# Head norms of the first mixer placed one weight unit later on VectorE

**Trace summary.** How to read it: one execution, slowest core, us unless ns; L and a number is a source line. 1 busy time by engine, 2 the same in 40 slices (tenths; PEclk the granted TensorE clock), 3 DMA queues, 4 the chain that set the end, 5 groups by cost and what they waited for, 6 DMA issues and landing times.

```text
span 1717.9 us, 29738 instructions
## 1 busy us (share of the span) xinstructions
PE 1665.8 (97%) x12092; PEld 1550.8 (90%) x12092; DVE 1185.4 (69%) x1739; ACT 952.0 (55%) x1302; POOL 635.2 (37%) x444
## 2 busy tenths in 40 slices
PE   8999999999989999999899999999899999999997
PEld 6988899999879999998899999999888888888885
DVE  4655655556655545898775555799777888788795
ACT  4556555336555533555454443555447777777774
POOL 4133442002334402143120001131138687886963
PEclk8999999999999999999999999999889999999999
DMA  8532444545334554533335454443318889888982
GB/s 289 200 124 99 148 172 182 186 174 195 113 122 174 182 196 172 188 139 110 145 112 195 179 178 172 163 148 137 135 73 318 336 333 336 328 333 327 348 341 109
DMA packets 50207, 339.90 MB, mean 198 GB/s; under 512 B 5575, under 2 KB 7839, under 8 KB 10351
## 3 DMA queue, kind: packets, MB, share of 16 engines
q1 hardware_dynamic: 47344, 328.79, 52.1%
q0 software_dynamic: 2720, 9.13, 1.7%
HBM read 336.76 MB, written 1.13 MB: 197 GB/s over the span
## 4 chain that ended last, share of the span: by engine, by line
PE 83%; ACT 6%; DVE 5%; issue 3%; POOL 2%; DMA 0%; SPq 0%; DVEq 0%; ACTq 0%; POOLq 0%
PE bank L483 15%; PE bank L485 15%; PE bank L484 15%; PE bank L907 4%; PE bank L908 4%; PE bank L909 4%; PE bank L619 3%; ACT wh L1126 3%; PE bank L620 2%; PE bank L621 2%; PE bank L938 2%; PE bank L940 2%; PE bank L939 2%; PE bank L972 1%; DVE wl L1565 1%
## 5 line engine op out<-in xcount | busy, mean ns | idle before, releaser
L1565 DVE TENSOR_TENSOR wl<-stg,wh 128x2048 fp32r<-128x2048 f32 (+1 forms) x310 | 678.8, 2195 | 264.0 <-ACT wh L1126 263.4
L1126 ACT ACTIVATE wh<-stg 128x2048 fp32r<-128x2048 f32 x310 | 592.0, 1911 | 211.5 <-PE bank L485 102.8
L483 PE MATMUL bank<-xh,wh 128*128 128x256 f32 (+1 forms) x1322 | 379.9, 287 | 3.5 <-DVE xl L1611 1.7
L485 PE MATMUL bank<-xh,wl 128*128 128x256 f32 (+1 forms) x1322 | 376.8, 285 | 0.0
L484 PE MATMUL bank<-xl,wh 128*128 128x256 f32 (+1 forms) x1322 | 376.0, 284 | 0.0
L2226 POOL TENSOR_TENSOR wl<-stg,wh 128x512 fp32r<-128x512 f32 x132 | 326.0, 2483 | 111.2 <-ACT wh L1126 93.4
L483 PEld LDWEIGHTS bank<-xh,wh 128*128 128x128 f32 x1322 | 249.3, 189 | 5.6 <-issue 4.9
L485 PEld LDWEIGHTS bank<-xh,wl 128*128 128x128 f32 x1322 | 249.4, 189 | 0.0
L484 PEld LDWEIGHTS bank<-xl,wh 128*128 128x128 f32 x1322 | 248.8, 188 | 0.1
L907 PE MATMUL bank<-wh,GH 128*128 128x512 f32 (+3 forms) x400 | 148.2, 370 | 1.6 <-ACT wh L1126 1.0
L908 PE MATMUL bank<-wh,GL 128*128 128x512 f32 (+3 forms) x400 | 146.4, 366 | 0.0
(11 more groups left out here) (324 smaller groups left out, 3349.1 us busy)
## 6 DMA issues: line engine op xcount, KB each, us to landing
stg<-in_w SPq DMA_DIRECT2D x310, 1024.0 KB, 4.8
BT<-bias_scratch POOLq DMA_DIRECT2D x3, 1024.0 KB, 11.5
BT<-bias_scratch POOLq DMA_DIRECT2D x1, 2048.0 KB, 13.0
BB<-bias_scratch POOLq DMA_DIRECT2D x2, 1024.0 KB, 6.9
res<-in_x SPq DMA_DIRECT2D x1, 1024.0 KB, 6.4
stg<-in_w SPq DMA_DIRECT2D x2, 512.0 KB, 7.4
BB<-bias_scratch POOLq DMA_DIRECT2D x2, 512.0 KB, 7.4
out<-res SPq DMA_DIRECT2D x4, 256.0 KB, 3.3
```

The source lines that it names most:

```text
L483: pe.matmul(out, wh, xh(kt), start=kt == 0, stop=False)
L485: ins = pe.matmul(out, wl, xh(kt), start=False, stop=kt == KT - 1)
L1126: act.activation(WH[u % NW][:, :], stg[u % NS][:, :], ACT.Copy).then_inc(*m.inc("w_high", u))
L1565: vec.tensor_tensor(WL[u % NW][:, 0:n], stg[u % NS][:, 0:n], WH[u % NW][:, 0:n].bitcast(F32), ALU.subtract).then_inc(*m.inc("w_low_v", u))
```

**Timings so far.**

- median of 3 runs: 1722.37 us
- lowest and highest run: 1720.05 and 1725.37 us
- the profiled execution: time, span: 1720.09 us, 1717.9 us
- TensorE matmuls busy: 1665.8 us (97%)
- TensorE weight loads busy: 1550.8 us (90%)
- VectorE busy: 1185.4 us (69%)
- ScalarE busy: 952.0 us (55%)
- GpSimd busy: 635.2 us (37%)
- mean granted TensorE clock: 0.985 of full speed

**Computes.**

```python
def rmsnorm(x, g):
    xf = x.astype(jnp.float32)
    y = xf * lax.rsqrt(jnp.mean(xf * xf, axis=-1, keepdims=True) + EPS)
    return (y * g.astype(jnp.float32)).astype(x.dtype)

def dsw_mixer(h, w_qkv, q_gain, k_gain, w_o, rel_bias):
    B, S, _ = h.shape
    G, Hg = DSW_N_GROUPS, DSW_HEADS_PER_GROUP
    qkv = (h @ w_qkv).reshape(B, S, 3, G, Hg, HEAD_DIM)
    q = rmsnorm(qkv[:, :, 0], q_gain)
    k = rmsnorm(qkv[:, :, 1], k_gain)
    v = qkv[:, :, 2]
    outs, lses = [], []
    for g, (window, dilation) in enumerate(DSW_GROUPS):
        o, lse = dsw_group(q[:, :, g].transpose(0, 2, 1, 3), k[:, :, g].transpose(0, 2, 1, 3),
                           v[:, :, g].transpose(0, 2, 1, 3), rel_bias, g * Hg, window, dilation)
...
    return o.astype(h.dtype) @ w_o
```

**Modification.** On VectorE the head norms become a function. In the first mixer they no longer come at the end of a group's key unit, but in the next unit, behind that unit's split and the attention job planned at its tile row 2, if there is one (the first group's norms stay at the end of its key unit). The turns of the third group move from the end of unit 8 to tile row 1 of unit 9, on TensorE and on ScalarE. The second mixer's order stays. No operation is added or taken away.

```diff
--- before.py
+++ after.py
@@ -151,7 +151,7 @@
 QKV = [(gi, kind) for gi in range(6) for kind in range(3)]
 MIXER = [dict(NGR=3, HG=8, HT=2, row0=0, NK=768, NCH=6, steps=(2, 5), last_steps=(1, 3, 5, 7), deep=3, groups=[(half, g, half) for half in range(2) for g in range(3)],
               order=QKV[:14] + [(5, 0), (5, 1), (4, 2), (5, 2)],
-              turns={(3, 5): 0, (6, 5): 1, (8, 7): 2, (12, 5): 3, (15, 1): 4, (16, 7): 5}, lead_from=15),
+              turns={(3, 5): 0, (6, 5): 1, (9, 1): 2, (12, 5): 3, (15, 1): 4, (16, 7): 5}, lead_from=15),
          dict(NGR=2, HG=16, HT=8, row0=24, NK=256, NCH=2, steps=(1, 3, 5, 7), last_steps=(1, 3, 5, 7), deep=5, groups=[(hq, hq // 2, hq % 2) for hq in range(4)],
               order=QKV[:12], turns={(3 * gi + 2, 7): gi for gi in range(4)}, lead_from=0)]
 AHEAD = 3
@@ -1669,11 +1669,27 @@
                     ins.then_inc(*m.inc("gains_scaled", 0))
                     dw_all = SM[:, OFF["dw"]:OFF["dw"] + 248]
                     vec.tensor_scalar(dw_all, dw_all, 0.5, None, ALU.mult).then_inc(*m.inc("taps_scaled", 0))
+                def head_norm(gi):
+                    o = gi % 2 * 16
+                    w.wait_ge(*m.of("head_sum", (l, gi, 1, 1)))
+                    vec.tensor_scalar(ssq[:, o:o + 16], ssq[:, o:o + 16], 1.0 / 64, EPS, ALU.mult, ALU.add).then_inc(*m.step("v_step"))
+                    w.wait_ge(*m.last("v_step"))
+                    rsqrt(ssq[:, o:o + 16], rr[:, o:o + 16], rtmp[:, o:o + 16], "head_rstd", (l, gi))
+                    w.wait_ge(*m.last("head_rstd"))
+                    for k2 in range(2):
+                        for tt in range(2):
+                            v = raw[k2 * 2 + tt].rearrange("p (h d) -> p h d", h=4)
+                            rb = rr[:, o + k2 * 8 + tt * 4:o + k2 * 8 + tt * 4 + 4].unsqueeze(2).to_broadcast([P, 4, 64])
+                            vec.tensor_tensor(v, v, rb, ALU.mult).then_inc(*m.inc("normed", (l, gi, k2, tt)))
+
                 for bi, (gi, kind) in enumerate(c["order"]):
+                    before, kind_before = c["order"][bi - 1]
                     for kt in range(KD):
                         sp.take(2)
                         if (bi, kt) in plan:
                             step(plan[bi, kt])
+                        if l == 0 and kt == 2 and bi > 2 and kind_before == 1:
+                            head_norm(before)
                     if bi == 0:
                         token_stats(st, TILES1, st6[:, 0, 0:2], 1.0 / (KD * P), EPS)
                         rsqrt(st6[:, 0, 0:2], st6[:, 1, 0:2], st6[:, 2, 0:2], "rstd", st)
@@ -1684,17 +1700,8 @@
                             w.wait_ge(*m.of("raw_sq", (l, gi, kind, tt)))
                             vec.reduce_sum(ssq[:, so:so + 4], sqr[kind * 2 + tt].rearrange("p (h d) -> p h d", h=4),
                                            AX).then_inc(*m.inc("head_sum", (l, gi, kind, tt)))
-                    if kind == 1:
-                        w.wait_ge(*m.last("head_sum"))
-                        vec.tensor_scalar(ssq[:, o:o + 16], ssq[:, o:o + 16], 1.0 / 64, EPS, ALU.mult, ALU.add).then_inc(*m.step("v_step"))
-                        w.wait_ge(*m.last("v_step"))
-                        rsqrt(ssq[:, o:o + 16], rr[:, o:o + 16], rtmp[:, o:o + 16], "head_rstd", (l, gi))
-                        w.wait_ge(*m.last("head_rstd"))
-                        for k2 in range(2):
-                            for tt in range(2):
-                                v = raw[k2 * 2 + tt].rearrange("p (h d) -> p h d", h=4)
-                                rb = rr[:, o + k2 * 8 + tt * 4:o + k2 * 8 + tt * 4 + 4].unsqueeze(2).to_broadcast([P, 4, 64])
-                                vec.tensor_tensor(v, v, rb, ALU.mult).then_inc(*m.inc("normed", (l, gi, k2, tt)))
+                    if kind == 1 and (l == 1 or gi == 0):
+                        head_norm(gi)
                 for i in rest:
                     step(i)
                     if i == n + 1:
```

**Forecast.** TensorE, busy nearly throughout the first mixer, was taken to set its time by its few waits. Terms of 0.1, 0.7 and 1.9 us added 2.7 us, giving 1725 us; range 1721 to 1728, chance 0.83 within 0.3%.

**Effect.** The kernel needs nearly the same time, 0.25% more.

The kernel with the change took 1724.63 us (median of 20 runs, 1722.04 to 1730.68), the kernel before 1720.74 us beside it. The ratio is 1.0025, with a 95% interval of 1.0017 to 1.0034: slower by 4.3 us, and by 2.9 to 5.9 us with the interval. The two medians are 3.9 us apart, within that interval. The profiled execution has a span of 1723.1 us.

The account below looks back on a forecast made before the run.

Parts of the forecast that it names:

- The wait at unit 12: Start of unit 12, first mixer: TensorE's wait of 1.98 us for job 4's bank goes, job 4 standing at about 101 to 102.
- The gain is given back by 111 us: Unit 12, wait ending at 110.69: job 5 stays at about 106.5, so the kernel stands where it stood, within 1 us.
- What it would bring if job 5 were not delayed: Unit 12, were job 5 not delayed: about 2 us would come back and the time be 1723 us.
- The third group's turns, a unit later: Third group's later turns: about 0.8 us, since the norms end after TensorE comes to them, hidden in unit 12's wait.
- The fifth group: Fifth group's turns, norms behind the split: 0.7 us of TensorE wait, estimated by the sixth group's spacing.
- The sixth group: Sixth group's turns: norms' first product ends at about 144.3 behind the split; TensorE waits 1.8 us, 1.9 in the sum.
- the sum of 2.7 us: First mixer: 0.1 us left at unit 12, 0.7 for the fifth group and 1.9 for the sixth.

**Why the prediction held, and which of its terms were off.**

A unit is 16 tiles of weights, a turn is TensorE's turning of one group's normalised queries and keys, and a job is the attention (scores, softmax, values) of a few heads; jobs 4 and 5 are the two that VectorE works on in unit 11 of the mixer, behind the split of that unit's weights. Times within the stage of the mixer, from the second group's turns to VectorE's split behind the last attention job, are of one profiled execution of each kernel.

The kernel was forecast at 1725 us, slower by less than 0.3%, and took 1724.63 us, 1.0025 times the time before (1.0017 to 1.0034). That the time lies within 0.4 us of 1725 is partly luck: the forecast added 2.7 us to 1722.37 us, the median of three runs, while beside the change the kernel before took 1720.74 us, and the slowing was 4.3 us by the ratio. The main cause of the slowing is the sixth group's norms: put behind a split of weights (2.29 us), they end too late for the turns that need them, and TensorE waits 1.89 us. Over the stage the change costs 3.22 us (111.48 against 108.26). With the sixth group's norms alone put back at the end of their key unit it fell to 0.80 us above before; with them alone made late in the kernel before, it rose by 2.16 us.

- **The wait at unit 12 goes.** The forecast was that job 4, moved ahead of the fourth group's norms, gives its bank back in time. It does: the wait of 1.98 us is gone, and job 4 starts 3.5 us earlier on the scale of before (101.44 against 104.97).
- **The gain is given back by 111 us.** The forecast was that job 5, now behind the norms, holds ScalarE's exponential and all that ScalarE does behind it in order, and so TensorE's next scores; 0.1 us was put down. Measured: the scores' second half starts 0.04 us later in the stage than before. TensorE waited here for 1.98, 0.34 and 0.79 us before (3.11 us), and for 0.72, 0.62 and 1.06 us after (2.40 us), and it came 0.95 us later. ScalarE's timeline after the change shows the queue (exponential, value copies, weight half, the copy TensorE waits for):

```profile
108.23 0.62 ACT L1176 ACTIVATE xc<-xc,zm 128x384 f32<-128x384 f32 x1 [3.47 <-DVE zm L1639]
...
108.84 0.82 ACT L1218 ACTIVATE VT<-bank,st 128x256 f32<-128x256 f32 x2
109.56 1.90 ACT L1126 ACTIVATE wh<-stg 128x2048 fp32r<-128x2048 f32 x1
111.36 0.87 ACT L1159 ACTIVATE PTm<-bank 128x512 f32<-128x512 f32 x2
```

  ScalarE is idle for 3.47 us until job 5 is through, and then does its next four things one after the other. The Trainium skill, "PSUM — Partial Sum Buffer", section "Engine vs sequencer instructions", says that the queues of ScalarE, VectorE and GpSimd are strict first-in, first-out; these rows agree, with a weight half of 1.90 us standing ahead of a copy that TensorE waited for.
- **What it would bring if job 5 were not delayed** was put at about 2 us. That was too little: with the fourth group's norms behind job 5 and the fifth and sixth group's back, the stage was 2.85 us below before, and 2.88 us below the same kernel with the norms ahead of job 5. The forecast counted the one wait on job 4's bank and called the wait of 0.79 us the next one; a wait of 0.34 us on GpSimd stood between them, and all three went. As the third group's turns still cost their 0.95 us in that kernel, unit 12 itself gave about 3.8 us (estimate, 2.85 and 0.95).
- **The third group's turns, a unit later, cost nothing in the end.** They were put at 0.8 us, paid before unit 12 and hidden in its wait. In the stage, the first scores behind them start 18.60 us after its beginning, against 17.65 us before: 0.95 us. Together with the gain of unit 12 that comes to nothing: the kernel with the fifth and sixth group's norms back has a stage 0.03 us from that of before, with these turns still late. How much of it the waits hid is not shown. VectorE's sums of unit 10 end 34.82 us into the stage, against 34.37 us before, so about half of the delay may have gone on along VectorE (estimate), and no run moves the fourth group's norms with the third group's turns in place.
- **The fifth group** was put at 0.7 us. Putting its norms back at the end of their key unit, beside the sixth group's, took 0.77 us off the stage (109.06 to 108.29).
- **The sixth group** was put at 1.8 us of wait and 1.9 us in the sum. The wait is 1.89 us, but the term was too small: 2.16 us with this alone, 2.42 us within the change. The products behind the wait also went slower within the change, at a lower granted clock, as the last section shows.

So the sum of 2.7 us was 3.2 us in the mixer. That lies within the interval of 2.9 to 5.9 us, but the other 1.1 us of the 4.3 us timed are not in the stage: in all five changed kernels the middle of the timed ratio is above what the stage shows, by 1.0 to 2.5 us. The spans of the profiled executions of before and after differ by 5.2 us: 1.27 us ahead of the stage, where TensorE's wait for the first input ended at 8.90 instead of 7.58 us, 3.22 us in it and 0.71 us behind it. The six profiled executions began the stage between 64.50 us (before) and 68.05 us, though TensorE does the same work up to there, and one execution of each doesn't tell how much of that is chance.

The timed runs have a lead. Their granted clock, averaged over the whole program, was 0.9845 in 33 runs of the kernel before, and 0.9833 in the change; with the sixth group's norms back it was 0.9834, with the fifth group's back as well 0.9840, with the fourth group's then behind job 5 0.9837, and with only the sixth group's late 0.9831. Among runs of one and the same kernel, those at a lower clock took longer, by about 1.2 us for each 0.001. By this estimate the lower clock goes with 1.5 us in the change, and with 1.4, 0.6, 0.9 and 1.7 us in the others, in this order, much of what the stage doesn't show. Some of it can be the clock within the stage, and whether the changes lower the clock elsewhere, and why, stays open.

**What to carry to other kernels.**

Work taken out of one engine's way stands in the way of what follows it: look for the next thing behind the spot that it is moved to (here job 5), not only for the thing that it was moved from. A move that is made for one place of a loop is made at all of them; ask at each turn how much time lies between the moved work and its reader. Here the fourth group had time for it and the fifth and sixth hadn't: with theirs left in place and the fourth group's behind both jobs, the stage was 2.85 us shorter than before, and the program took 0.9989 of its time (0.9980 to 0.9998).

**What the runs showed of the hardware.**

In the profiled execution of the change, TensorE's granted clock fell from 1.00 to 0.50 (1.2 of its 2.4 GHz) soon after the wait of 1.89 us at the sixth group's turns (it was 0.50 from 148 to 149 us), and was back at 1.00 from 151 us on. In the kernel with only the sixth group's norms late it stayed at 1.00 after a wait of 1.88 us. Stretches of both, first of the change, then of that kernel (start and end, length, then the busy time of TensorE's matmuls, weight loads, VectorE, ScalarE, GpSimd, the granted clock, the DMA share and GB/s); the last of each begins 0.9 us after the turns start:

```profile
144.00:146.40 2.40, 0.51 (x6) 0.30 (x4) 2.06 (x11) 0.00 (x0) 0.00 (x0) 1.00 0.69 222
146.40:147.30 0.90, 0.90 (x8) 0.90 (x9) 0.90 (x3) 0.15 (x1) 0.00 (x0) 0.97 1.03 437
147.30:151.00 3.70, 3.70 (x21) 3.70 (x20) 0.05 (x1) 3.57 (x7) 0.00 (x0) 0.54 0.08 33
```

```profile
143.40:145.30 1.90, 0.04 (x1) 0.00 (x0) 1.66 (x9) 0.00 (x0) 0.00 (x0) 1.00 0.80 272
145.30:146.20 0.90, 0.88 (x7) 0.88 (x8) 0.90 (x3) 0.13 (x1) 0.00 (x0) 1.00 0.99 419
146.20:149.90 3.70, 3.70 (x37) 3.41 (x36) 0.07 (x1) 3.70 (x7) 0.00 (x0) 1.00 0.10 42
```

In 3.70 us TensorE began 21 matmuls at the lower clock and 37 at the higher. From the start of the turns to the next scores it took 4.84 us (146.40 to 151.24) and, in the other kernel, 3.28 us (145.32 to 148.60). Of these 1.56 us at most 0.26 us show in the stage (2.42 against 2.16 us): in the other kernel TensorE waits 1.27 us for GpSimd at 155.48 us, ahead of a job's scores, and in the change, which comes there later, it doesn't. Whether the clock falls there in every execution, no run tells.

One small operation of the norms took four times as long beside a GpSimd instruction. VectorE's timeline of the change in unit 11, and GpSimd's:

```profile
103.45 0.20 DVE L1588 TENSOR_SCALAR st<-st 128x16 int32<-128x16 int32 x1
103.67 0.69 DVE L1590 TENSOR_SCALAR st<-st 128x16 int32<-128x16 int32 x1
104.40 0.18 DVE L1593 TENSOR_TENSOR st<-st 128x16 f32<-128x16 f32 x1
```

```profile
103.44 2.21 POOL L2261 TENSOR_SCALAR Lm<-Lm,zm 128x768 f32<-128x768 f32 x1 [3.30 <-DVE zm L1649]
```

The same operation takes 0.17 to 0.18 us in the change's other groups, and again 0.69 us in this place in both kernels that leave the fourth group's norms ahead of job 5 and put others back; so job 5 stands 0.5 us later still. The operations right before and behind it, beside the same GpSimd instruction, took 0.20 and 0.18 us, and with the fourth group's norms behind job 5 the same operation ran beside GpSimd in 0.17 us. The Trainium skill, "SBUF — State Buffer", section "Who interferes with whom", says that VectorE and GpSimd share one pair of ports under an exclusive lock. The same page of the Trainium skill, section "SBUF: two separate sides", says that where a VectorE operation needs that pair, the one that comes second is blocked for the other's whole instruction; here VectorE's operation ended at 104.36 us, well before GpSimd's 2.21 us were over, so the measured delay is 0.5 us, and that the port is its cause is not shown.
